# A two-layer hybrid decoder trunk: exchanged row halves in the chunk inversion, and another order and other banks in the recurrence

## The chip, the cores and the metric

The kernel runs on all 8 cores of one Trainium2 chip. The metric is the device time of the slowest core in microseconds (us), as the median of several runs. Each core has a tensor engine (PE, with its weight loads listed apart as PEld), a vector engine (DVE), a scalar engine (ACT), GpSimd (POOL) and a sync engine (SP) that issues the DMA transfers. Products of PE are written to PSUM, which has 8 banks of 512 fp32 columns on 128 partitions; from there DVE or ACT copies them to SBUF.

## The reference, cut to what matters

The trunk has two layers. The first projects the input, feeds a gated linear attention (GLA) and an RWKV-7 mixer, and projects back; the second is a sliding-window attention. The change touches the first layer only. Its recurrence is:

```python
def step(S, inp):                     # RWKV-7, 8 heads of 64
    r_t, w_t, k_t, v_t, a_t, b_t = inp
    sa = jnp.einsum('bhvk,bhk->bhv', S, a_t)
    S = S * w_t[:, :, None, :] + sa[..., None] * b_t[:, :, None, :] + v_t[..., None] * k_t[:, :, None, :]
    return S, jnp.einsum('bhvk,bhk->bhv', S, r_t)
...
S, out = lax.scan(step, S0, (r, decay, k, v, -kk, kk * a))
```

1024 steps are not taken one by one. The sequence is cut into 16 chunks of 64 tokens. Within a chunk the effect of all `sa` on each other is a triangular 64x64 system for each head, whose inverse can be found without knowing the state. Once all inverses are there, the state goes from chunk to chunk with a few products.

## The kernel before

Everything is fp32. The 8 heads lie in 4 pairs (`PAIRS`): of each pair one head fills partitions 0 to 63 and the other 64 to 127. The program of the first layer is a row of blocks, each of which starts on all engines once the block before has ended on all of them:

- `project0` (0 to 278 us): the input projections, bound by PE. Late in it, `diagonal_blocks` (line 493) forms the 16x16 diagonal blocks of the triangular systems in two halves of 8 chunks, and DVE inverts these (lines 816 to 819) while PE projects on.
- `invert_chunks` (279 to 349.8 us): joins the small inverses to 64x64 ones and multiplies them out, two chunks (one even, one odd) to a round, 8 rounds.
- `run_chunks` (349.8 to 438 us): the recurrence, 16 steps, with the GLA chunks woven in.
- `mix_and_out_project` and the whole second layer follow.

**A round of the inversion.** PE makes for each of the two chunks: `u0` (64 columns a product), `xt1` (64), `turn_a` (64), `u1` (64), `y` (128), `a_prod` for a later chunk (128), and `w` (64, two factors). A product has 64 rows of contraction and 64 output partitions, so it fills one of the four quadrants of the 128x128 array. In all of these but `w` the head on the lower partitions writes the lower output partitions and the head on the upper ones the upper, so that two quadrants out of four are used. `w` writes all four combinations of lower and upper: the `rows` of the operands by a product and the other half of the output partitions by the next, the lower rows into one bank and the upper ones into the other. Each fp32 product is recorded as two matmuls and two weight loads, so a group of 16 products reads x32 in the trace. Each stage is followed by a copy or a masked copy of 256 or 512 columns: `keep_xt1`, `keep_at`, `keep_y`, `keep_ab`, `keep_w_even` on ACT, and `join` (levels 0 and 1, which write M0 and M1), `set_x0` (with a transpose), `keep_l`, `keep_w_odd` on DVE. These are written per chunk, so most of them come twice in a round. DVE has three more jobs here that belong to the GLA: a chain of 12 tiny products (`decay_suffix`) in round 1 and one wide product each in rounds 2 and 3. POOL has nothing to do.

**A step of the recurrence.** For step c PE makes `u(c)` from the state; ACT copies it (`keep_u`); PE makes `state(c)` from it; DVE adds the decayed old state to that (line 1398) and so gives the state for `u(c+1)`. Around this chain stand: POOL's `decay_kb` (line 1192, four instructions a chunk into `KBG`, whose turned form the state product needs), DVE's `decay(c+1)` (line 1390), the GLA tiles of chunks 0 to 11 (`turn_gla_tile` and `sum_gla_*` on PE, `keep_gla_tile` on DVE) and from step 6 on the four GLA tail chunks (`attend_gla`, `turn_gla`, `products_gla`, `turn_gla_output`, then `norm_gla` and `gate_gla` on DVE), and the read-out products `r_products`, followed by `keep_r_products` on DVE. What comes after what on each engine is the order of the tuples in `stages((...))`. Each engine takes its instructions strictly in that order, so one that waits holds up all behind it. `project_gla`, at the end of a step from step 12 on, multiplies by the output weights; it needs all four gated GLA chunks. `attend_gla` and `turn_gla_output` share one bank before, which is why `attend_gla` waits for `g_gated`:

```python
def attend_gla(j):
    ...
    after(pe, "g_gated", j - 1)
```

## Time and profile before

| | us |
|---|---|
| median of 3 runs | 549.16 (548.24 to 550.02) |
| the profiled execution, whole | 549.17 |
| its span, slowest core (core 2) | 547.4 |
| PE busy | 496.3 (91% of the span) |
| DVE busy | 355.8 (65%) |
| ACT busy | 274.0 (50%) |
| POOL busy | 116.4 (21%) |
| spans of the 8 cores | 545.0 to 547.4 |

The span runs from the first to the last instruction of a core; 1.8 us of the execution's time lie outside. All cores run the same program. Busy shares are averages over stages with different limits, and matmul times overlap each other by some 0.2 us, so stages are read by the starts of groups of instructions rather than by their durations. The granted clock of PE is 0.976 of the full one over the span of this core; it falls to half in a few short stretches.

### The profile page before, as it was taken

How to read it: one execution, taken by the hardware profiler on the slowest of the kernel's cores; microseconds unless marked ns; L12 is line 12 of the kernel's file. 1: busy time of each engine (PE TensorE's matmuls, PEld its weight loads, DVE VectorE, ACT ScalarE, POOL GpSimd, SP SyncE). 2: the span in 40 equal slices, each digit the busy share in tenths (PEclk: the TensorE clock that was granted, in tenths of full speed). 3: DMA queues.
4: the chain of work that ended last, by engine and by line, in shares of the span. 5: the costliest groups of instructions: out<-in, count | busy, mean ns of one | idle time of the engine just before them, and what ended most of it. 6: DMA issues, size and time to landing. Idle time of an engine off the chain costs nothing. (4 is left out here: it accounts for less than half of the span.)

```text
span 547.4 us, 12872 instructions; the slowest of 8 cores (545.0 to 547.4 us)
## 1 busy us (share of the span) xinstructions
PE 496.3 (91%) x5392; PEld 411.5 (75%) x5392; DVE 355.8 (65%) x719; ACT 274.0 (50%) x513; POOL 116.4 (21%) x107
## 2 busy tenths in 40 slices
PE   0989987999999999999989999788987998999995
PEld 0889765778787778888879999677774654898883
DVE  1654738694966699999945765467674267484462
ACT  3856946677858254631154445566763342213332
POOL 1401000000002331431300000487432000724501
PEclk9999989899999999999999999999987999999999
DMA  8902121222213421221000000350000079578301
GB/s 221 305 2 61 27 67 38 78 78 51 67 38 78 116 79 38 78 77 49 0 5 5 4 4 5 108 205 1 2 2 1 1 222 317 120 232 262 119 1 38
DMA packets 11433, 43.84 MB, mean 80 GB/s; under 512 B 1936, under 2 KB 3056, under 8 KB 10864
## 3 DMA queue, kind: packets, MB, share of 16 engines
q1 hardware_dynamic: 11376, 43.02, 26.0%
q8 instruction: 43, 0.70, 0.5%
q14 instruction: 14, 0.11, 0.1%
HBM read 42.49 MB, written 0.52 MB: 79 GB/s over the span
## 5 line engine op out<-in xcount | busy, mean ns | idle before, releaser
L238 PE MATMUL ps<-HNH,WH 128*128 128x512 f32 (+2 forms) x208 | 69.9, 355 | 6.5 <-ACT VQ L564 6.5
L238 PE MATMUL ps<-HNL,WH 128*128 128x512 f32 (+2 forms) x208 | 68.5, 348 | 0.0
L229 PE MATMUL ps<-HNH,WH 128*128 128x512 f32 (+2 forms) x176 | 62.5, 355 | 0.0
L229 PE MATMUL ps<-HNH,WL 128*128 128x512 f32 (+2 forms) x176 | 61.3, 348 | 0.0
L229 PE MATMUL ps<-HNL,WH 128*128 128x512 f32 (+2 forms) x176 | 61.2, 348 | 0.0
L1192 POOL TENSOR_TENSOR KBG<-BK,G 64x256 f32<-64x256 f32 x60 | 37.4, 642 | 101.9 <-POOLq L885 82.8
L238 PEld LDWEIGHTS ps<-HNH,WH 128*128 128x128 f32 x208 | 40.9, 196 | 16.5 <-issue 10.9
L238 PEld LDWEIGHTS ps<-HNL,WH 128*128 128x128 f32 x208 | 40.9, 197 | 4.6
L241 PE MATMUL ps<-HNH,WL 128*128 128x512 f32 (+2 forms) x208 | 40.3, 336 | 0.0
L229 PEld LDWEIGHTS ps<-HNH,WH 128*128 128x128 f32 x176 | 33.8, 192 | 5.8 <-issue 2.0
L229 PEld LDWEIGHTS ps<-HNL,WH 128*128 128x128 f32 x176 | 33.8, 192 | 4.2
L229 PEld LDWEIGHTS ps<-HNH,WL 128*128 128x128 f32 x176 | 33.9, 192 | 3.9
L241 PEld LDWEIGHTS ps<-HNH,WL 128*128 128x128 f32 x208 | 32.9, 189 | 4.1
L365 POOL TENSOR_TENSOR WL<-WR,WH 128x1024 fp32r<-128x1024 f32 x8 | 20.3, 2542 | 44.9 <-PE ps L229 39.3
L365 POOL TENSOR_TENSOR WL<-SG,WH 128x1024 fp32r<-128x1024 f32 x1 | 2.4, 2377 | 123.4 <-PE ps L229 123.4
L562 ACT ACTIVATE RAW<-ps,par 128x512 f32<-128x512 f32 (+1 forms) x22 | 14.2, 647 | 25.5 <-PE ps L229 25.5
L1398 DVE TENSOR_TENSOR VSU<-VQ,ps 64x256 f32<-64x256 f32 x30 | 12.5, 418 | 21.6 <-PE ps L1224 21.4
L1479 ACT ACTIVATE VSU<-ps 64x256 f32<-64x256 f32 x32 | 12.1, 379 | 28.5 <-PE ps L1224 28.2
L383 PE MATMUL ps<-ident,BK 128*128 128x128 f32 x64 | 10.8, 317 | 15.7 <-DVE BK L670 15.3
L817 DVE TENSOR_TENSOR VQ<-VQ 128x480 f32<-128x480 f32 (+14 forms) x30 | 23.8, 793 | 1.0
L1783 POOL CAST WO1H<-BK 128x1024 fp32r<-128x1024 f32 x8 | 8.5, 1062 | 72.4 <-POOLq L1551 54.6
L365 POOL TENSOR_TENSOR WL<-RAW,WH 128x1024 fp32r<-128x1024 f32 x6 | 15.2, 2530 | 34.7 <-PE ps L229 25.0
(304 smaller groups left out, 1175.3 us busy)
## 6 DMA issues: line engine op xcount, KB each, us to landing
WR<-in_w0t SPq DMA_DIRECT2D x15, 512.0 KB, 3.6
GV<-in_w1t SPq DMA_DIRECT2D x10, 512.0 KB, 5.4
BK<-in_x SPq DMA_DIRECT2D x8, 512.0 KB, 12.0
A<-in_w0t SPq DMA_DIRECT2D x8, 512.0 KB, 3.7
WO<-in_wout SPq DMA_DIRECT2D x1, 4096.0 KB, 17.5
BK<-in_wout SPq DMA_DIRECT2D x1, 4096.0 KB, 24.0
W1B<-in_w1t SPq DMA_DIRECT2D x8, 512.0 KB, 5.6
RAW<-in_w0t SPq DMA_DIRECT2D x6, 512.0 KB, 3.6
```

The costliest lines, as they stand in the source:

```text
L229: last = pe.matmul(out, a, b, start=(k == 0 and i == 0), stop=(k == n - 1 and i == 2))
L238: pe.matmul(out, ah, b, start=(k == 0 and i == 0), stop=False)
L241: last = pe.matmul(out, lows(k)[0], highs(k)[1], start=False, stop=(k == n - 1))
L365: ins = pool.tensor_tensor(WL[:, n % 2], landing(n), WH[:, n % 3].bitcast(F), ALU.subtract)
L383: last = pe.transpose(PS[4 + g % 4][:, j * P:(j + 1) * P], XR[:, 2 * i + j, k * P:(k + 1) * P], ident[:])
L562: act.activation(RAW[:, n % 2, c0 + 1:c0 + 1 + width], bank[:, 0:width], ACT.Copy, scale=mu)
L817: link(dve.tensor_tensor(step[:, :, :, 0:r], step[:, :, :, 0:r], x[:, :, :, r:r + 1].to_broadcast([P, 2, NC, r]), ALU.mult))
L1192: ins = pool.tensor_tensor(KBG[d % 2][rows, :, at_half, :], BK[rows, i, :, cols(d)], G[rows, :, d:d + 1].to_broadcast([C, PAIRS, C]), ALU. ...
L1398: ins = dve.tensor_tensor(of_parity(VS[(c + 1) % 2][rows], e), SD[rows], by_pair(BANK_S, rows), ALU.add)
L1479: ins = act.activation(of_parity(VU[c % 2][rows], e), by_pair(BANK_U, rows), ACT.Copy)
L1783: pool.tensor_copy(high[:, k, :], raw[:, k, :]).then_inc(wo1_split, 1)
```

## The change

1. **Inversion.** Both chunks of a round are handled by one instruction on DVE and ACT: the tiles get a dimension for the two chunks, and the copies read 256 columns of two neighbouring banks at once (512 in all). On PE, `a_prod`, `turn_a`, `u1` and `y` become `crossed`: the odd chunk writes the opposite half of the output partitions, and products of the even and the odd chunk alternate. `u0` and `xt1` stay straight. So that straight ones still match, the odd chunks' tiles between `a_prod` and `u1` hold the two heads of a pair exchanged; in `project0`, `diagonal_blocks` writes the odd chunks exchanged too, even chunks first, with a wait of PE for its own even products between them. `y` is made in two groups of two pairs in two bank pairs, so that `keep_y` starts on the first. The order of a round is new: the next round's `u0` stands between `y` and `w`.
2. **Recurrence.** On DVE `keep_gla_tile` stands ahead of `decay`. `turn_gla_output` writes the bank of `r_products`, no longer that of `attend_gla`: `attend_gla` loses its wait for `g_gated`, `r_products` gets it, and `turn_gla_output` waits for `ar_kept` (the copy of `r_products`). `attend_gla` stands ahead of `r_products`. POOL's last product, on `RT`, waits for the last GLA norm.
3. **Start of the recurrence.** The first two chunks' decayed keys (`decay_kb(0)`, `decay_kb(1)`, eight instructions of POOL) are made during the inversion, in a `KBG` that lives longer, and so is the load of the square root's table on ACT. POOL also sets up M1 (2 instructions that ACT made before).

The core of the diff:

```diff
+                chunks = range(half * NC // 2, (half + 1) * NC // 2)
+                for c in (*chunks[0::2], *chunks[1::2]):
+                    if c == chunks[1]:
+                        last.then_inc(a_prod, 1)
+                        pe.wait_ge(a_prod, 2 * half + 1)
...
+        def _(pool):
+            for _, rows in halves():
+                ins = pool.tensor_copy(M1[rows].rearrange("p u q t -> p (u q) t"),
+                                       ident[rows, rows].unsqueeze(1).to_broadcast([C, STREAMS * PAIRS, C]))
+            ins.then_inc(s["units_m1"], 1)
+            for d in range(2):
+                decayed_keys(pool, KBG, BK, G, d)
...
+            def crossed(bank, lhs, rhs, done, n=C, pairs=range(PAIRS)):
+
+                for i, q in enumerate(pairs):
+                    for u in both:
                         for h, rows in halves():
+                            out = slice((h + u) % 2 * C, ((h + u) % 2 + 1) * C)
+                            last = pe.matmul(psum[out, bank + u, i * n:(i + 1) * n], lhs(u, q, rows), rhs(u, q, rows), start=True, stop=True)
+                last.then_inc(s[done], 1)
...
+            def y(r):
+
+                after(pe, "l_kept", r + 1)
+                after(pe, "at_kept", r + 1)
+                for g, bank in enumerate((BANK_Y, BANK_U)):
+                    crossed(bank, lambda u, q, rows: XT1[rows, u, q], lambda u, q, rows: L[r % 2][rows, u, q], "y_prod", 2 * C,
+                            range(g * PAIRS // 2, (g + 1) * PAIRS // 2))
...
+            for r in range(ROUNDS):
+                join_m1(r)
+                if r + 1 < ROUNDS:
+                    keep_l(r + 1)
+                    join_m0(r + 1)
+                keep_w_odd(r)
+                if r + 2 < ROUNDS:
+                    set_x0(r + 2)
...
             def attend_gla(j):
                 after(pe, "gs_set", 1)
                 after(pe, "g_att_kept", j)
-                after(pe, "g_gated", j - 1)
...
             def turn_gla_output(j):
                 after(pe, "g_norm", j + 1)
-                after(pe, "g_att_kept", min(j + 2, TAILS))
+                after(pe, "ar_kept", j + 1)
                 after(pe, "g_gated", j)
                 for q in R2:
-                    last = pe.transpose(PS[BANK_A][:, (GP + q) * P:(GP + q + 1) * P], GO[:, q], ident[:])
+                    last = pe.transpose(PS[BANK_R][:, q * P:(q + 1) * P], GO[:, q], ident[:])
...
                 after(pe, "ar_kept", j)
+                after(pe, "g_gated", j)
...
             pool.wait_ge(s["staged_r"], TAILS)
+            after(pool, "g_norm", TAILS)
             pool.tensor_tensor(RT[:], RT[:], BK[:, 0, :, T0:T], ALU.mult).then_inc(s["rk"], 1)
```

PE in the inversion, the round that begins with `u1` of the first two chunks. Before (`ABI`, `XT1I` and so on are the tiles named above; `BK,A` is `a_prod`, `ident,A` is `turn_a`, `M1I,YI` is `w`):

```order
L897 MATMUL ps<-XT1I,ABI 64x64 x16
L897 MATMUL ps<-LI,XT1I 64x128 x16
L897 MATMUL ps<-BK,A 64x128 x8
L942 MATMUL ps<-M1I,YI 64x64 x32
L897 MATMUL ps<-XT0I,ABI 64x64 x16
L897 MATMUL ps<-BK,A 64x128 x8
L897 MATMUL ps<-M0I,X0I 64x64 x16
L897 MATMUL ps<-ident,A 64x64 x16
```

And of the change:

```order
L943 MATMUL ps<-XT1I,AB0I 64x64 x16
L943 MATMUL ps<-L0I,XT1I 64x128 x16
L934 MATMUL ps<-XT0I,AB1I 64x64 x16
L995 MATMUL ps<-M1I,YI 64x64 x32
L934 MATMUL ps<-M0I,X0I 64x64 x16
L943 MATMUL ps<-ident,A 64x64 x16
L943 MATMUL ps<-BK,A 64x128 x16
```

The numbers of products are the same. Line 934 is the straight helper and line 943 the crossed one; `u0` has moved ahead of `w`, and `a_prod` to the end.

DVE at the first steps of the recurrence, before:

```order
L1390 TENSOR_TENSOR VQ<-VSU,G 64x256 x2
L1403 COPY KTOK<-ps 128x256
L1404 COPY VTOK<-ps 128x512
L1398 TENSOR_TENSOR VSU<-VQ,ps 64x4x64 x2
L1390 TENSOR_TENSOR VQ<-VSU,G 64x256 x2
```

And of the change:

```order
L1449 COPY KTOK<-ps 128x256
L1450 COPY VTOK<-ps 128x512
L1436 TENSOR_TENSOR VQ<-VSU,G 64x256 x2
L1444 TENSOR_TENSOR VSU<-VQ,ps 64x4x64 x2
L1449 COPY KTOK<-ps 128x256
```

The two copies of a GLA tile now come ahead of the decay of the state.

PE at the end of step 8 and the start of step 9, before (`ident,KTOK` is `turn_gla_output`, `WS,BK` is `r_products`, the first two products on `VQ` are `attend_gla`, `VSU,WS` is `u`):

```order
L1343 MATMUL ps<-ident,KTOK 128x128 x2
L1354 MATMUL ps<-WS,BK 64x64 x16
L1304 MATMUL ps<-VQ 64x64 x4
L1309 MATMUL ps<-ident,VQ 64x64 x4
L1224 MATMUL ps<-VSU,WS 64x64 x8
```

And of the change:

```order
L1388 MATMUL ps<-ident,KTOK 128x128 x2
L1349 MATMUL ps<-VQ 64x64 x4
L1354 MATMUL ps<-ident,VQ 64x64 x4
L1400 MATMUL ps<-WS,BK 64x64 x16
L1270 MATMUL ps<-VSU,WS 64x64 x8
```

`attend_gla` and `r_products` have changed places, ahead of the next `u`.

## Rows read from the trace of the kernel before

**Rows 1.** Busy time by stretch; then PE clock, DMA share, GB/s.
```profile
core 2: us, PE busy (x) PEld busy (x) DVE busy (x) ACT busy (x) POOL busy (x), PEclk, DMA share, GB/s
279.00:350.00 71.00, 67.17 (x2050) 66.07 (x2051) 42.21 (x106) 35.40 (x81) 0.20 (x1) 1.00 0.02 4
...
354.00:358.00 4.00, 3.92 (x47) 3.23 (x48) 1.43 (x3) 2.43 (x5) 3.73 (x8) 0.62 0.89 303
```

**Rows 2.** Timeline, PE, one inversion round: start, us, line, form, count [idle].
```profile
290.90 1.13 PE L897 MATMUL ps<-XT0I,ABI 64*64 64x64 f32 x32
291.83 1.07 PE L897 MATMUL ps<-BK,A 64*64 64x128 f32 x16
...
295.50 1.95 PE L897 MATMUL ps<-LI,XT1I 64*64 64x128 f32 x32
297.25 0.96 PE L897 MATMUL ps<-BK,A 64*64 64x128 f32 x14
...
298.06 1.20 PE L942 MATMUL ps<-M1I,YI 64*64 64x64 f32 x62
299.06 1.13 PE L897 MATMUL ps<-XT0I,ABI 64*64 64x64 f32 x32
```

**Rows 3.** Groups by line, 278 to 350 us: busy, mean ns | idle before, releaser.
```profile
L1064 ACT ACTIVATE YI<-ps 128x512 f32<-128x512 f32 x16 | 9.6, 598 | 13.6 <-PE ps L897 13.6
...
L993 DVE COPY WS<-ps 128x512 f32<-128x512 f32 x8 | 5.5, 685 | 2.7 <-PE ps L942 2.7
```

**Rows 4.** Timeline, ACT, DVE and PE, edges and extras of the inversion.
```profile
278.92 1.70 ACT L1041 ACTIVATE M0I<-ident 64x256 f32<-64x256 f32 x4 [0.29 <-PEq L327]
...
299.41 2.15 DVE L1001 TENSOR_TENSOR small<-small,GG 128x2 f32<-128x2 f32 x11
...
301.97 1.15 PE L897 MATMUL ps<-M0I,X0I 64*64 64x64 f32 x32 [0.91 <-DVE M0I L986]
...
348.81 0.69 DVE L993 COPY WS<-ps 128x512 f32<-128x512 f32 x1 [2.72 <-PE ps L942]
```

**Rows 5.** Timeline, four engines, start of the recurrence.
```profile
349.78 1.28 ACT L1520 ACT_TABLE_LOAD   x1 [0.38 <-PEq L885]
...
349.80 7.78 POOL L1192 TENSOR_TENSOR KBG<-BK,G 64x256 f32<-64x256 f32 x12 [82.82 <-POOLq L885]
...
350.60 1.45 DVE L1390 TENSOR_TENSOR VQ<-VSU,G 64x256 f32<-64x256 f32 x2
...
352.58 0.66 PE L1263 MATMUL ps<-ident,KBG 128*128 128x128 f32 x4 [2.13 <-POOL KBG L1192]
...
358.73 0.69 PE L1224 MATMUL ps<-VSU,WS 128*64 128x64 f32 x16 [0.23 <-DVE VSU L1398]
```

**Rows 6.** Timeline, PE: a wait in step 2, `u(5)` and `u(6)`.
```profile
364.74 0.44 PE L1287 MATMUL ps<-VTOK,KTOK 128*64 128x128 f32 x4 [1.18 <-DVE VTOK L1404]
...
374.88 0.69 PE L1224 MATMUL ps<-VSU,WS 128*64 128x64 f32 x16 [0.20 <-DVE VSU L1398]
...
378.43 0.69 PE L1224 MATMUL ps<-VSU,WS 128*64 128x64 f32 x16 [0.79 <-DVE VSU L1398]
```

**Rows 7.** Timeline, PE, DVE and POOL, steps 9 to 12 of the recurrence.
```profile
400.68 0.45 PE L1304 MATMUL ps<-VQ 64*64 64x64 f32 x8 [1.82 <-DVE SG L1441]
...
407.36 0.69 PE L1224 MATMUL ps<-VSU,WS 128*64 128x64 f32 x16
...
411.84 2.57 DVE L1434 TENSOR_SCALAR KTOK<-KTOK,small 128x128 f32<-128x128 f32 x2
...
411.94 2.39 POOL L1216 TENSOR_TENSOR RT<-RT,BK 128x1024 f32<-128x1024 f32 x1
...
414.34 0.84 DVE L1390 TENSOR_TENSOR VQ<-VSU,G 64x256 f32<-64x256 f32 x2
...
416.44 6.39 PE L1366 MATMUL ps<-WO,SG 128*128 128x512 f32 x8 [0.67 <-DVE SG L1441]
```

**Rows 8.** Timeline, PE, the diagonal blocks of the first half.
```profile
184.76 3.95 PE L493 MATMUL ps<-BK,A 64*64 64x64 f32 x128
```

More of the change, by code:

```diff
@@ L844, in cols, with decayed_keys, invert_chunks @@
     return slice(c * C, (c + 1) * C)
-def invert_chunks(nc, sb, sem, ctx, PS, A0, BK, XB, WS, GK, GG, small, ident, strict, masks, joint_in, next_tables, next_tables_in):
+def decayed_keys(pool, KBG, BK, G, d):
+    for e, rows in halves():
+        for i in range(2):
+            at_half = i if e else 1 - i
+            last = pool.tensor_tensor(KBG[d % 2][rows, :, at_half, :], BK[rows, i, :, cols(d)],
+                                      G[rows, :, d:d + 1].to_broadcast([C, PAIRS, C]), ALU.mult)
+    return last
+def invert_chunks(nc, sb, sem, ctx, psum, A0, BK, XB, WS, GK, GG, small, ident, strict, masks, joint_in, G, KBG, next_tables,
+                  next_tables_in):
     suffix = small[:, 32:32 + GP * NP].rearrange("p (q c) -> p q c", q=GP)
@@ L889, in _ @@
                 sp.dma_start(dst, src).then_inc(next_tables_in, 16)
+        @block.gpsimd
+        def _(pool):
[5 more added lines that the diff above has]
+                decayed_keys(pool, KBG, BK, G, d)
         @block.tensor
         def _(pe):
-            def product(bank, lhs, rhs, done, n=C):
-                for q in range(PAIRS):
-                    for h, rows in halves():
-                        last = pe.matmul(PS[bank][rows, q * n:(q + 1) * n], lhs(q, rows), rhs(q, rows), start=True, stop=True)
-                last.then_inc(s[done], 1)
@@ L946, in _, with straight @@
-            for c in both:
-                a_prod(c)
-            for r in range(ROUNDS):
-                now = [STREAMS * r + u for u in both]
-                coming = [c + STREAMS for c in now if c + STREAMS < NC]
-                for stage, chunks in ((u0, now), (a_prod, coming[:1]), (xt1, now), (turn_a, now), (u1, now), (y, now),
-                                      (a_prod, coming[1:]), (w, now)):
-                    for c in chunks:
-                        stage(c)
+            def straight(bank, lhs, rhs, done):
+                for u in both:
+                    for q in range(PAIRS):
+                        for _, rows in halves():
+                            last = pe.matmul(psum[rows, bank + u, q * C:(q + 1) * C], lhs(u, q, rows), rhs(u, q, rows), start=True, stop=True)
+                last.then_inc(s[done], 1)
@@ new lines, in u0, with xt1 @@
+            def u0(r):
+                after(pe, "xt0_set", r + 1)
+                after(pe, "ab_kept", r + 1)
+                after(pe, "y_kept", 2 * r - 1)
+                straight(BANK_Y, lambda u, q, rows: AB[r % 2][rows, u, q], lambda u, q, rows: XT0[rows, u, q], "u0_prod")
+            def xt1(r):
+                after(pe, "m0_kept", r + 1)
+                after(pe, "y_kept", 2 * r)
+                straight(BANK_U, lambda u, q, rows: X0[rows, u, q], lambda u, q, rows: M0[rows, u, q], "xt1_prod")
@@ new lines, in w @@
+            def w(r):
+                after(pe, "m1_kept", r + 1)
+                after(pe, "y_kept", 2 * r + 2)
+                for u in both:
+                    for q in range(PAIRS):
+                        for i in range(2):
+                            for h, rows in halves():
+                                out = slice((h + i) % 2 * C, ((h + i) % 2 + 1) * C)
+                                last = pe.matmul(psum[out, BANK_W + h, (u * PAIRS + q) * C:(u * PAIRS + q + 1) * C],
+                                                 Y[rows, u, q, 1 - i], M1[rows, u, q], start=True, stop=True)
+                last.then_inc(s["w_prod"], 1)
@@ new lines, in keep_xt1, with keep_at, keep_y @@
+            def keep_xt1(r):
+                after(act, "xt1_prod", r + 1)
+                after(act, "y_prod", 2 * r)
+                act.activation(XT1[:], by_pair(BANK_U), ACT.Copy).then_inc(s["xt1_kept"], 1)
+            def keep_at(r):
+                after(act, "at_prod", r + 1)
+                after(act, "y_prod", 2 * (r - 1))
+                act.activation(L[r % 2][:, :, :, 1, :], by_pair(BANK_Y), ACT.Copy).then_inc(s["at_kept"], 1)
+            def keep_y(r):
+                for g, bank in enumerate((BANK_Y, BANK_U)):
+                    after(act, "y_prod", 2 * r + g + 1)
+                    after(act, "w_prod", r)
+                    pairs = slice(g * PAIRS // 2, (g + 1) * PAIRS // 2)
+                    act.activation(Y[:, :, pairs].rearrange("p u q k t -> p u (q k t)"), banks(bank), ACT.Copy).then_inc(s["y_kept"], 1)
@@ L1120, in run_chunks @@
     KB = [buf(f"KB{i}", [P, PAIRS, P]) for i in range(2)]
-    KBG = [buf(f"KBG{i}", [P, PAIRS, 2, C]) for i in range(2)]
     ART, RF = ([WS[:, 2 * j + i] for j in range(TAILS)] for i in range(2))
@@ L1188, in decay_kb @@
                 after(pool, "kb_turn", d - 1)
[L1189 to L1195 removed]
+                decayed_keys(pool, KBG, BK, G, d).then_inc(s["kbg_set"], 1)
+                pool.wait_ge(s["kbg_set"], d - 1)
             def zero(i):
```

272 lines of the change are left out of this document (115 added, 157 removed).

## The prediction

> **What bounds the kernel now.** Three stretches are touched, so I read the busy time by stretch first, then the timeline of each stretch engine by engine. In the inversion PE has work in 67.2 of 71 us [rows 1], and a round's groups follow each other with hardly a gap: from one `u0` at 290.90 to the next at 299.06 are 8.16 us [rows 2]. DVE and ACT are busy for 42 and 35 us of the 71, POOL for none. So the inversion is bound by PE's group after group, and only there does a cut pay. In the recurrence it is the other way: PE often waits, and what sets the pace is the chain u, copy on ACT, state product, addition on DVE, or whatever stands in front of one of its links. Step 5 takes 378.43 − 374.88 = 3.55 us [rows 6], with nothing in front but the chain itself; I take that as the floor of a step. From step 12 on PE is full with the output product again.
>
> The blocks are separated by a barrier, so what one block gives goes into the sum as a whole, as long as nothing outside arrives late. The output weights are loaded from the start of the recurrence and are not needed before 416 us, so there is room.
>
> **Inversion: the pace of PE.** I read group starts, since durations overlap. Straight, 16 products of 64 columns (recorded x32): 291.83 − 290.90 = 0.93 us, 58 ns each. Straight, 16 products of 128 columns: 297.25 − 295.50 = 1.75 us. `w`, 32 products of 64 columns that go over all four quadrants: 299.06 − 298.06 = 1.00 us, 31 ns each, so nearly twice the rate [rows 2]. If the crossed groups run at the pace of `w`, then `u1` and `turn_a` take 16 × 31 ns = 0.50 us each and `y` and `a_prod` half of 1.75, 0.88 us each. A round is 0.93 × 2 (`u0`, `xt1`) + 0.50 × 2 + 0.88 × 2 + 1.00 (`w`) = 5.62 us of PE, where it was 0.93 × 4 + 1.75 × 2 + 1.00 = 8.2 us.
>
> **Inversion: what is late next.** From the start of `u1` at 0 I follow the new order, with 0.25 us from the last start of a group to the start of its reader and 0.1 us back. `u1` to 0.50, first group of `y` to 0.94. `keep_y` reads it from 1.18 and takes 0.60 [rows 3]; so `u0`, which writes the same banks, starts at 1.88, while PE has only the second group of `y` (to 1.38): a new stall of 0.50 us. `u0` runs to 2.81, `w` to 3.81. M0 must be there for `xt1`: DVE has `join_m1` (0.75 to 1.45, 512 columns out of PSUM at 0.69 as for L993 [rows 3]), `keep_l` (to 2.2), then `join_m0` from 3.05 to 3.75: just in time, 0.03 us. `xt1` to 4.77, `turn_a` to 5.27, `a_prod` to 6.15, and `keep_xt1` is done at 5.6. So a round takes 5.62 + 0.53 = 6.15 us. DVE's sum in a round is six instructions of about 0.7, 4.3 us, and ACT's six of 0.6, 3.6 us: both fit.
>
> The edges. At the start DVE clears X0 (0.5), fills and turns it (1.4), and `u0` begins about 2.1 us into the block, as before; then `keep_l` and `join_m0` (1.4), `xt1`, `turn_a`, `a_prod`, so `u1` of round 0 stands at 278.9 + 6.6 = 285.5. ACT's set-up falls from 8 instructions (two times 1.70 us [rows 4]) to 2 wider ones. The table load of 1.28 us [rows 5] lies on ACT while PE and DVE make `u0` and M0: it costs nothing, and its cover is 1.4 us wide. POOL's two copies and eight decays of about 0.65 us (7.78 / 12 [rows 5]) end near 285.5; M1 is joined at 286.3. The decay chain of 2.15 us on DVE in round 1 [rows 4] makes `join_m1`, then M0 of the next round late; PE waited 0.91 us for it before, I work out 1.1 now. The two wide GLA products fit. Rounds 0 to 6: 7 × 6.15 + 1.1 = 44.1; minus 0.45 since the last round has no `a_prod` ahead; last round to the end of its copies 4.4. End at 285.5 + 44.1 − 0.45 + 4.4 = 333.6, where it was 348.81 + 0.69 = 349.5 [rows 4]. **Inversion: −15.9; I take −15.6** for small waits that I don't see.
>
> Bounds: at best the new stall vanishes, 8 × 0.5 better, −19, but nothing in the order hides it, so I keep −17 as the end. At worst each round loses another 0.4 us to reading two banks at once or to later handovers: −12.5.
>
> Here a rule meets a row. `u0` writes, from both halves of the rows at once, different partitions of one bank, and takes 58 ns a product [rows 2], half of what two after the other would need if `w`'s 31 ns are four at a time. `w` sends the two row halves to different banks; the crossed groups put both row halves of one chunk into one bank, and both banks are in use by all. The Trainium skill (TensorEngine Tiling (Array Packing), section Restrictions and Gotchas) says that different row tiles can't access the same PSUM bank simultaneously. By that rule the crossed groups would not reach the pace of `w`, and the round would stay near its old 8.2 us; the straight groups of this trace speak against it. That result is the first rival.
>
> **Diagonal blocks.** 128 recorded matmuls take 3.95 us [rows 8] and remain 128; the two new waits of PE for its own products cost one emptying of the array each, about 0.2 to 0.3 us by the gap between the last start and its end. DVE's inverses follow later by as much but have 4 us to spare before the block ends. **+0.5** (0 to +0.8).
>
> **Start of the recurrence.** Before, PE waits 2.13 us for `KBG` at 352.58, POOL's twelve instructions last until 357.6, the table load of 1.28 stands in front of the first copy of ACT [rows 5], and in the stretch from 354 to 358 the granted clock is 0.62, between the full 2.4 GHz and 1.2 GHz, after PE had hardly worked [rows 1]. `u(1)` starts at 358.73. Now: `turn_v` at 349.8, `turn_kb` and the tile by 351.7, `u(0)` at 351.8 (ACT's copy of v, 1.19, is the last it waits for), its copy until 353.3, `state(0)` until 354.0; DVE has copied the tile and decays until 354.2 (0.84 alone, 1.45 beside POOL [rows 5, 7]), adds until 355.05, `u(1)` at 355.3: −3.4.
>
> **Tile ahead of decay.** In steps 2 and 4 `state` stood behind a sum that waited over 1 us for the tile copy, 1.18 in step 2 [rows 6]. With the copies first that wait goes. But the decay (0.84 to 1.45) now stands right before the addition: copies 0.28 + 1.05, decay 1.45, addition 0.85 make 3.65, against the floor of 3.55. From `u(1)` to `u(6)` it took 378.43 − 358.73 = 19.7 [rows 5, 6]; now 5 × 3.65 = 18.25: −1.45. Together −4.9 at `u(6)` (−4 to −5.5).
>
> **Steps 6 to 12.** `attend_gla(3)` no longer waits 1.82 us [rows 7]. Against that `r_products(1)` waits for the gate in the place of `attend_gla(2)` and is longer by 0.4; and in step 10 `turn_gla_output(2)` now waits for the copy of `r_products(2)`, behind an addition and a decay on DVE, with `u(11)` queued behind it on PE. I count it through: `u(11)` comes 0.5 us earlier relative to `u(6)` (before: 407.36), less if the clock falls after a PE wait of 2.6 us.
>
> Then the last norm. Before, its second half waits on DVE for POOL's `RT` product and the two take 2.57 us in place of about 0.6 [rows 7]. Now POOL starts only after the norm. But the next on DVE is the decay (0.84), two instructions that read SBUF twice, as POOL's does. The first gets through; the second waits for POOL, as the second half of the norm did, about 2.2 us. Behind the decay stands the copy of `r_products(3)`, and for that `turn_gla_output(3)` now waits, and for it the gate and `project_gla`. So the stall moves and a link is added: `project_gla(0)` comes 0.4 us later relative to `u(6)` than before. The Trainium skill (SBUF — State Buffer, section on who interferes with whom) calls the shared port an exclusive lock for which a product with two SBUF inputs competes with GpSimd's reads; the 2.57 us agree, and it leaves open for this place only who comes first. If DVE's second half came first, `project_gla(0)` would stand 2 us earlier. I take the stall. **Recurrence: −4.9 + 0.4 and 0.2 for the clock = −4.3** (−2 to −8, the lower end with both the stall and the half clock at `project_gla` gone, whose 6.39 us [rows 7] are long for eight matmuls).
>
> **Sum.** 549.2 (the profiled execution, which is also the median) − 15.6 + 0.5 − 4.3 = 529.8 us.
>
> **The rivals.**
> - *Crossed groups don't overlap* (the rule above). Then a round is 8.2 us of PE and the stall of 0.5 comes on top, though the wait of the old rounds goes: inversion about 0, sum near 545.5. For it: the bank pattern isn't that of `w`. Against: the straight groups.
> - *The chain of a round takes over.* PE would have 5.6 us of work but wait for `keep_y`, M0 and `keep_xt1` by 1 us more a round, since DVE and ACT now finish both chunks at once and a chunk no longer covers the other: +8, 538. For it: M0 is ready only 0.03 us ahead. Against: each link was counted from a row.
> - *Slower.* Two row halves in one bank with the other bank shared as well make the crossed products go one at a time: 116 ns each for 64 columns, 219 for 128. A round would be 1.86 + 1.00 + 32 × 0.116 + 32 × 0.219 + 0.5 = 14.1 us, 8 × 5.9 = 47 us more, less the recurrence's 4: near 592. It decides from where the four crossed groups of a round take over 5.7 us together (they take 5.4 straight, 2.8 by my count), as the recurrence's gain is then used up. For it nothing in the trace but that the pattern isn't there; against it `w`.
> - *DVE's decay comes before POOL*: 2 us better, 527.8.
>
> **How the numbers follow.** Forecast, with the decay's order either way: 0.83. No overlap 0.05, chain 0.08, slower 0.03, and 0.01 that it does nothing measurable. The range adds the ends: best −17 + 0 − 8 = 524.2, worst −12.5 + 0.8 − 2 = 535.5; I take 524 to 536, which leaves out the rivals at 538 and above and a little of the forecast's own. Faster by over 0.3% (1.6 us, about what can be told from no change here): 0.94; within 0.3%: 0.02; slower: 0.04.
>
> **What would show it.** Crossed groups of 16 products at 0.50 and 0.88 us between starts, against 0.93 and 1.75, show the overlap; `u1` to `u1` of 6.15 us with one PE wait of 0.5 before `u0`, ended by ACT, shows the round. A recurrence whose `u(1)` stands 5.5 us after the barrier (before 8.9), no wait of PE for `KBG` or the table, and clock 1.00 there, show the start. In steps 1 to 5, DVE's addition following its decay without a gap shows that the decay is the last link. A wait of over 2 us at the last decay and a PE gap before `turn_gla_output(3)` show the moved stall. Wrong would be the whole if crossed groups kept 0.93 us, or if the rounds were uneven.

## The result, and the profile after

| | before | after |
|---|---|---|
| median | 548.97 us (548.24 to 550.02) | 542.66 us (540.31 to 543.70, 4 runs) |
| profiled execution | 549.17 | 540.31 |
| spans of the cores | 545.0 to 547.4 | 532.7 to 538.5 |

The ratio is 0.988, 95% interval 0.985 to 0.991: 1.2% faster, 6.3 us by the medians, where 19.4 us were forecast; 542.7 lies above the range of 524 to 536. The cores have also drifted apart: 5.8 us between the first and the last, where it was 2.4, and the time is that of the last. Some executions of any kernel run in a slower state; the medians in this document take them in, the ratios compare the others alone.

The windows of core 5, the slowest (level with core 0), answer to [rows 1]; the second stretch is the place where the recurrence starts, as far behind the inversion as there.

```profile
core 5: us, PE busy (x) PEld busy (x) DVE busy (x) ACT busy (x) POOL busy (x), PEclk, DMA share, GB/s
276.90:344.00 67.10, 53.39 (x2048) 49.02 (x2048) 37.82 (x63) 30.50 (x52) 6.30 (x10) 0.95 0.02 4
352.00:356.00 4.00, 3.16 (x52) 2.49 (x50) 1.90 (x6) 1.93 (x4) 2.59 (x5) 1.00 0.90 311
```

PE's busy time in the inversion fell from 67.2 to 53.4 us, 13.8 us, yet the stretch got only about 4 us shorter. PE now idles there, and no other engine has come near to full. The timeline of PE for a round of the same core shows where (it answers to [rows 2]):

```profile
286.29 0.70 PE L943 MATMUL ps<-XT1I,AB0I 64*64 64x64 f32 x32
286.77 1.09 PE L943 MATMUL ps<-L0I,XT1I 64*64 64x128 f32 x32
288.25 1.09 PE L934 MATMUL ps<-XT0I,AB1I 64*64 64x64 f32 x30 [0.39 <-ACT YI L1118]
...
289.20 1.13 PE L995 MATMUL ps<-M1I,YI 64*64 64x64 f32 x62
...
291.21 0.52 PE L943 MATMUL ps<-ident,A 64*64 64x64 f32 x22
292.34 0.34 PE L943 MATMUL ps<-ident,A 64*64 64x64 f32 x8 [0.61 <-issue]
292.50 1.08 PE L943 MATMUL ps<-BK,A 64*64 64x128 f32 x32
293.38 0.67 PE L943 MATMUL ps<-XT1I,AB1I 64*64 64x64 f32 x32
...
300.50 0.39 PE L943 MATMUL ps<-ident,A 64*64 64x64 f32 x10 [1.06 <-issue]
```

Group by group the forecast holds: `u1` takes 0.48 us between starts, `a_prod` 0.88, and `u0` waits 0.39 for `keep_y`. But `turn_a` stops after 22 of its records, 0.61 us, and a round later after 19, 1.06 us. The releaser is "issue": no semaphore is missing, and half the group has already run. The view of PE's waits has over the whole inversion of this core (in all, times, longest):

```profile
PE ps L943 <- issue: 5.3, 7, 1.1
...
PE ps L934 <- issue: 1.3, 4, 0.4
```

On the eight cores these pauses make 9 to 12 stops and 5.4 to 6.7 us of idle time. The profile lets each begin at the modelled end of the last matmul. From the start of the last matmul before a stop to the start of the next one it is 8.1 to 9.5 us a core, in 10 to 13 stops; sums of stops further down are counted in this second way. The same view of the kernel before has no wait marked "issue" in the inversion. Counted over all records of PE, waits for semaphores included, the stops lie exactly 256 instructions apart, or a multiple of that, on every core. The view of DMA traffic of core 2 over the same stretch, 285 to 301 us, shows what moves at those times; its second line has 40 slices of 0.4 us:

```profile
GB/s 0 0 0 41 0 0 0 0 0 0 0 0 0 41 0 0 0 0 0 0 0 0 41 0 0 0 0 0 0 0 0 41 0 0 0 0 0 20 0 0
...
q8 instruction: 4, 0.07, 1.8%
```

Four packets of the queue for instructions, each 16,384 bytes, at intervals of 3.6 to 4.0 us. If a packet holds 256 instructions, one takes 64 bytes; over the whole kernel each core gets 43 packets on this queue, room for 11,008, and PE has 11,004 records. In the records of core 2 PE enters a new block of 256 at 285.42, 289.07, 292.59, 296.58, 300.50 and 304.70. A packet starts 0.8 to 1.8 us after the entry, takes 0.9 to 1.3, and the next block is entered 1.3 us after its landing at the earliest. A block so lasts 3.3 to 4.4 us on the eight cores. A round has 512 weight loads and matmuls and some waits, so two blocks: the rounds (from `u1` to `u1`) take 7.1 to 8.2 us but for the last, mean 7.3 to 7.5. This reading, that PE eats its program faster than it is delivered, is what the experiments had to test.

The start of the block, same core, PE, then DVE, then POOL (answers to [rows 4]):

```profile
279.51 1.97 PE L934 MATMUL ps<-XT0I,AB0I 64*64 64x64 f32 x32 [1.53 <-DVE XT0I L1030]
282.38 1.86 PE L934 MATMUL ps<-M0I,X0I 64*64 64x64 f32 x30 [0.90 <-DVE M0I L1043]
...
277.61 1.10 DVE L1022 COPY_PREDICATED X0I<-MK,VQ 128x512 f32<-128x512 int32 x1
278.75 0.71 DVE L1030 STREAM_TRANSPOSE XT0I<-X0I 128x512 f32<-128x512 f32 x1
...
276.87 1.26 POOL L921 COPY M1I<-ident 64x512 f32<-64x512 f32 x2 [11.95 <-POOLq L328]
```

DVE's fill of X0 takes 1.10 us beside POOL's copies (0.78 in the mean of all eight), PE waits 1.53 us, and from 279 to 286 us its clock is granted at the lower level of 1.2 GHz: 1.97 us for `u0`, which takes 1.09 at the full one. Four cores lose the clock there and reach `u1(0)` 9.4 to 9.5 us after the first product; four have the same wait, keep the clock and reach it after 6.9.

The copies (groups by line, inversion) are as forecast, and answer to [rows 3]:

```profile
L1118 ACT ACTIVATE YI<-ps 128x512 f32<-128x512 f32 x16 | 8.7, 594 | 3.0 <-PE ps L943 3.0
...
L1054 DVE COPY WS<-ps 128x512 f32<-128x512 f32 x8 | 5.5, 692 | 4.4 <-PE ps L995 4.4
```

The recurrence on core 2, whose clock is full at its start (timeline; `u(1)`, a decay and its addition, `u(5)`, `u(6)`, then steps 10 to 12; answers to [rows 5, 6, 7]):

```profile
344.27 0.63 PE L1302 MATMUL ps<-ident,VQ 128*128 128x128 f32 x4 [1.07 <-PEq L912]
...
349.83 0.69 PE L1270 MATMUL ps<-VSU,WS 128*64 128x64 f32 x16 [0.20 <-DVE VSU L1444]
...
350.72 0.85 DVE L1436 TENSOR_TENSOR VQ<-VSU,G 64x256 f32<-64x256 f32 x2
...
352.27 0.85 DVE L1444 TENSOR_TENSOR VSU<-VQ,ps 64x256 f32<-64x256 f32 x2 [0.69 <-PE ps L1270]
...
363.84 0.69 PE L1270 MATMUL ps<-VSU,WS 128*64 128x64 f32 x16 [0.21 <-DVE VSU L1444]
...
367.39 0.69 PE L1270 MATMUL ps<-VSU,WS 128*64 128x64 f32 x16 [0.78 <-DVE VSU L1444]
...
394.80 0.41 PE L1388 MATMUL ps<-ident,KTOK 128*128 128x128 f32 x2 [2.20 <-issue]
...
400.02 2.90 DVE L1436 TENSOR_TENSOR VQ<-VSU,G 64x256 f32<-64x256 f32 x2
400.27 2.35 POOL L1262 TENSOR_TENSOR RT<-RT,BK 128x1024 f32<-128x1024 f32 x1 [0.82 <-DVE KTOK L1480]
...
403.74 0.41 PE L1388 MATMUL ps<-ident,KTOK 128*128 128x128 f32 x2 [3.75 <-issue]
...
404.99 5.02 PE L1412 MATMUL ps<-WO,SG 128*128 128x512 f32 x8
```

Here "issue" stands ahead of a group's first record and hides a wait for several semaphores: at 403.74 `turn_gla_output(3)` waits for the copy of `r_products(3)`, which stands on DVE behind the decay of 2.90 us. Cut into pieces, mean of the 8 cores (us):

| | before | after | slowest core after |
|---|---|---|---|
| inversion, first product to last | 69.7 | 64.4 | 66.2 |
| recurrence, from there to `u(15)` | 86.5 | 80.9 | 83.9 |

### The profile page after: what moved, and what is told of

Its sections match the earlier page's. It is cut to its first block and busy times, and to the rows that moved or that the text cites. A ratio compares the mean times of both kernels' runs of the same rounds, so it can differ in the third digit from the quotient of the medians.

```text
span 538.5 us, 12712 instructions; the slowest of 8 cores (532.7 to 538.5 us)
## 1 busy us (share of the span) xinstructions
PE 479.8 (89%) x5392; PEld 394.0 (73%) x5392; DVE 351.4 (65%) x678; ACT 267.3 (50%) x483; POOL 117.3 (22%) x109
## 5 line engine op out<-in xcount | busy, mean ns | idle before, releaser
L239 PE MATMUL ps<-HNH,WH 128*128 128x512 f32 (+2 forms) x208 | 68.3, 347 | 6.5 <-ACT VQ L570 6.5
L239 PE MATMUL ps<-HNL,WH 128*128 128x512 f32 (+2 forms) x208 | 67.1, 341 | 0.0
L230 PE MATMUL ps<-HNH,WH 128*128 128x512 f32 (+2 forms) x176 | 62.5, 355 | 0.0
L230 PE MATMUL ps<-HNL,WH 128*128 128x512 f32 (+2 forms) x176 | 61.2, 348 | 0.0
```

Of the source, the lines that this page charges most:

```text
L230: last = pe.matmul(out, a, b, start=(k == 0 and i == 0), stop=(k == n - 1 and i == 2))
L239: pe.matmul(out, ah, b, start=(k == 0 and i == 0), stop=False)
```

## The experiments

Two theories for the rounds. **Supply**: PE lacks instructions; what counts is their number, and columns cost nothing until they take longer than a block takes to arrive. **Conflict**: crossed products hinder each other or the copies, and the stops are its sign. A third cause, the wait and the clock at the start, is separate. In the expectations A, where it stands, is the reading of the trace given above, and C the conflict. Numbers below are medians, and the ratios are to before on the same chip: 548.5 us beside the change again, `turn_a` straight, no crossing and merged `w`; 548.8 beside the start, the two parts alone and the moved stall; 549.8 beside the wide products and the three runs at the end.

**The change again**, as the measure of its neighbours.

> The changed kernel itself once more, on the chip of the next three, as their reference. In its first trace PE stopped in the middle of a group, without any wait of the program, always 256 PE instructions after the last such stop, and an instruction transfer of 16,384 bytes (256 of 64 bytes) ran each time. Theory S (supply): PE gets its instructions in pieces of 256, one piece every 3.6 to 4.1 us at best, whatever they are; a round has 512, so it can't be shorter than 7.2 to 8.2 us. Theory C (conflict): crossed products collide in PSUM with each other or with the readers of the banks, and PE stands still for that. Both expect the first result again: 542 to 543 us, rounds of 7.1 to 8.2 us, 9 to 13 stops in mid-group per core.

541.28 us, ratio 0.985 (0.981 to 0.990). Its rounds are a little shorter than in the first trace, mean 7.1 to 7.4 us, and two cores lose the clock at the start.

**More columns' time, as many instructions**: `turn_a` straight. This kernel multiplies by a block of zeros there and leaves the transposed part out, so its output is wrong and only its time is of use. (Operands are cut to `...` in this edit and some below.)

```diff
-                crossed(BANK_Y, lambda u, q, rows: A0[...], lambda u, q, rows: ident[rows, rows], "at_prod")
+                straight(BANK_Y, lambda u, q, rows: A0[...], lambda u, q, rows: ident[rows, C:] if rows.start == 0 else ident[rows, 0:C], "at_prod")
```

> turn_a, in which most stops fall, goes straight instead of crossed: the same number of PE instructions, 0.45 us more work a round. It multiplies by a block of zeros, so the transposed part of the systems is left out and the output is not the reference's. Theory S: rounds stay at 7.1 to 8.2 us, the stops get shorter by about 0.45 us each second piece, the time is that of the change within 1 us. Theory C: the stops of 0.6 to 1.3 us in turn_a go, rounds fall by 0.4 to 0.8 us, the time by 3 to 6 us.

539.81 us, ratio 0.984 (0.981 to 0.987), the same as the change within the intervals. PE's work per round is 0.45 us longer and the rounds stay (mean 7.2 to 7.5); the stops fall to 4.1 to 5.8 us a core. Timeline of PE, core 2, the same place in two rounds:

```profile
293.86 0.39 PE L934 MATMUL ps<-ident,A 64*64 64x64 f32 x6 [0.17 <-issue]
...
301.10 0.50 PE L934 MATMUL ps<-ident,A 64*64 64x64 f32 x10 [0.24 <-issue]
```

The slower group fills the stop. So that crossing is free to be given up here, and it isn't what makes the stops.

**No crossing at all**, all else as in the change.

```diff
-                            out = slice((h + u) % 2 * C, ((h + u) % 2 + 1) * C)
+                            out = rows
```

> Everything of the change but the crossing: all groups straight, odd chunks not exchanged, the same order, banks, widths and instruction count, the correct result. PE's own work is 8.2 us a round, plus the wait for keep_y. Theory S: stops gone or nearly (8.2 us of work take longer than two pieces take to come), rounds 8.2 to 8.7 us, so the crossing is worth only 0.6 to 1.2 us a round here: 5 to 9 us slower than the change, about as slow as the kernel before plus 0 to 2 less the recurrence's gain. Theory C: the stops are gone as well, so this run alone doesn't tell them apart; under C the crossed kernel without its stops would stand at 6.15 us a round.

551.30 us, ratio 1.004 (1.002 to 1.006): 10 us worse than the change. The groups have their old pace again, for `a_prod` and `u1` 1.75 and 0.93 us (timeline, core 2), and a stop still comes:

```profile
294.03 1.92 PE L943 MATMUL ps<-BK,A 64*64 64x128 f32 x32
295.78 1.10 PE L943 MATMUL ps<-XT1I,AB1I 64*64 64x64 f32 x32
296.71 1.92 PE L943 MATMUL ps<-L1I,XT1I 64*64 64x128 f32 x32
...
303.26 0.50 PE L943 MATMUL ps<-ident,A 64*64 64x64 f32 x10 [0.94 <-issue]
```

That was not expected: the rounds take 8.4 to 9.9 us but for the last, not 8.2 to 8.7, and have 3 to 7 us of stops a core, though two blocks of 4 us would fit. The wide groups lie together, so blocks of 5.4 us take turns with short ones of 2.9 to 4.5. Some short ones of 2.9 us pass without a stop, mostly in the first rounds; why others don't stays open. Crossing overlaps, and is worth 10 us.

**Fewer instructions in `w`**: one product over all 128 output partitions for two; `y` reads its two factors in reversed order where needed.

```diff
-                        for i in range(2):
-                            for h, rows in halves():
-                                out = slice((h + i) % 2 * C, ((h + i) % 2 + 1) * C)
-                                last = pe.matmul(psum[out, BANK_W + h, ...], Y[rows, u, q, 1 - i], M1[rows, u, q], ...)
+                        for h, rows in halves():
+                            last = pe.matmul(psum[:, BANK_W + h, ...], Y[rows, u, q].rearrange("p k t -> p (k t)"), M1[rows, u, q], ...)
```

> w takes both factors as one stationary operand of 128 columns (the moving operand of y reads its two factors in the other order where needed), so 16 products of 64x128 in place of 32 of 64x64: the same result, about the same PE time (0.93 for 1.00 us by the straight pace), 64 PE instructions fewer of 512. Theory S: a round falls in proportion, from 7.5 to about 6.6 us, 6 to 8 us in all. Theory C: nothing of the stops goes, at most 0.1 us a round, under 1 us in all.

536.52 us, ratio 0.978 (0.975 to 0.981). No stop on any core, but rounds of 7.2 us, because the merged `w` is slow (timeline, core 2):

```profile
295.14 2.00 PE L994 MATMUL ps<-M1I,YI 64*128 64x64 f32 x32
297.07 1.09 PE L934 MATMUL ps<-M0I,X0I 64*64 64x64 f32 x30
```

1.93 us for 16 products, 121 ns each, where 0.93 was expected and 32 products over a quadrant take 1.0. Fewer instructions take the stops away, but this run changed PE's work too and so does not separate the theories by itself.

**Fewer instructions, the same columns and waits**: `u0`, `xt1` and `u1` as 8 products of 128 columns, 416 instructions a round for 512. Half of the products of these groups are left out and others stand in their place, so the inverses are wrong and only the time is of use. Of the three edits one is shown:

```diff
-                straight(BANK_Y, ..., lambda u, q, rows: XT0[rows, u, q], "u0_prod")
+                wide(BANK_Y, ..., lambda u, q, rows: XT0[rows, u, q:q + 2].rearrange("p q t -> p (q t)"), "u0_prod")
```

> The change with u0, xt1 and u1 made as 8 products of 128 columns each in the place of 16 of 64: the same columns and the same waits, but 96 fewer instructions of PE in a round (416 for 512). It leaves out half of these products and puts others in their place, so the joined inverses are not computed; only the time is of use. Supply theory (PE cannot get a block of 256 instructions in less than some 3.5 to 4.0 us): 416 instructions are 1.63 blocks, 5.7 to 6.5 us a round, so the rounds fall from 7.1-7.5 to 6.2-6.5 us (the work and the copies set about 6.2), the stops in mid-group fall from 7-10 us a core to under 2, and the time is 7 to 10 us under that of the change, about 533. Rival (the chain over ACT and DVE or crossed products that hinder each other make the rounds 7.1 or more): columns and handovers are unchanged, so the rounds stay at 7.1 or more and the time at 541.

532.42 us, ratio 0.970 (0.967 to 0.972). Timeline of PE, core 2:

```profile
294.25 0.66 PE L951 MATMUL ps<-XT1I,AB1I 64*64 64x128 f32 x16
294.69 1.17 PE L951 MATMUL ps<-L1I,XT1I 64*64 64x128 f32 x32
296.16 0.98 PE L942 MATMUL ps<-XT0I,AB0I 64*64 64x128 f32 x14 [0.31 <-ACT YI L1127]
...
300.10 0.39 PE L951 MATMUL ps<-ident,A 64*64 64x64 f32 x10 [0.57 <-issue]
...
301.19 0.61 PE L951 MATMUL ps<-XT1I,AB0I 64*64 64x128 f32 x14
```

Rounds without a stop take 6.0 to 6.1 us, near the forecast's 6.15; the mean is 6.3 to 6.6, with 3 to 7 stops and 2 to 4 us a core (under 2 was expected). The inversion takes 55 to 59 us in place of 61 to 66 in the two traces of the change. What PE computes in time is the same: the groups take as long as before (0.44 us from `u1` to `y`, 0.48 in the change), and the copies and waits are unchanged. The number of instructions has changed, so it is what held the rounds. Conflict falls: all four crossed groups are there. That the number counts by way of the delivery rests on where the stops fall: in this run and all others that have them they lie multiples of 256 instructions apart, to within one record.

**The start**: POOL's copies wait for DVE's fill of X0, and PE makes `turn_a(0)` first (into the banks of `w`), while it would wait.

```diff
+            after(pool, "x0_set", 1)
...
             a_prod(0)
+            turn_a(0)
             u0(0)
             xt1(0)
-            turn_a(0)
             a_prod(1)
```

> Only the first 8 us of the inversion differ from the change: POOL starts on M1 and the decayed keys after DVE has filled X0, and the first turn_a comes ahead of u0 (into the banks of w), so that PE is not without work for 1.5 us. The correct result. In the change, the first u0 stands 2.63 us after the block's first product, behind a fill of X0 that took 1.10 in place of 0.75 us, and on half of the cores the clock fell at that point to 1.2 GHz for 6.8 us and u1 of round 0 came 2.5 us later. Theory A (the gap lets the clock fall): the first u0 comes 0.3 us sooner, no core shows the low clock there, u1 stands 6.4 us after the start on every core (6.9 or 9.5 before), and the slowest core's time falls by 2 to 3 us. Theory B (the clock falls there for what comes before, the end of the projection, whatever the gap): some cores still show it, under 1 us is gained.

536.35 us, ratio 0.978 (0.976 to 0.981). All 8 cores reach `u1(0)` after 6.2 us (6.4 expected), none with a low clock there. By the ratios that is some 4 us under the change, where 2 to 3 were expected; the intervals of both, 1.3 and 2.3 us either way, cover the difference. The two edits were made together, so which of them keeps the clock is not shown. PE and DVE, core 5:

```profile
280.33 0.67 PE L944 MATMUL ps<-ident,A 64*64 64x64 f32 x32
281.71 1.15 PE L935 MATMUL ps<-XT0I,AB0I 64*64 64x64 f32 x32 [0.72 <-DVE XT0I L1032]
...
280.16 0.76 DVE L1024 COPY_PREDICATED X0I<-MK,VQ 128x512 f32<-128x512 int32 x1
```

The fill takes 0.76 us instead of 1.10; in the run with the old recurrence below, where POOL makes only the two copies and no decays, it still takes 1.10, so it is the copies that slow it.

**Parts alone.** The old inversion with the new recurrence and its early start (the edit cut to its core and set against the change):

```diff
-                for c in (*chunks[0::2], *chunks[1::2]):
...
+                for c in chunks:
...
-            def crossed(bank, lhs, rhs, done, n=C, pairs=range(PAIRS)):
...
+            def product(bank, lhs, rhs, done, n=C):
...
+                for q in range(PAIRS):
+                    for h, rows in halves():
+                        last = pe.matmul(PS[bank][rows, q * n:(q + 1) * n], lhs(q, rows), rhs(q, rows), start=True, stop=True)
```

> The inversion and the diagonal blocks of the kernel before with the recurrence of the change, its early keys and its early table load. The correct result. If the parts add up: against the kernel before, the inversion stays at 69.7 us, the recurrence is 3 to 7 us shorter (first step 3.3, steps 1 to 5 2.1, steps 6 to 12 0 to -2 depending on the clock, the output products after them 1.5), together 4 to 6 us faster. If the early keys disturb the old inversion by the port they share with DVE, the first rounds show it by over 1 us.

543.55 us, ratio 0.990 (0.987 to 0.993): −5.3 us against before. Inversion 69.6 to 69.8 on all cores, spans within 3 us. And the new inversion with the old recurrence:

```diff
-            for d in range(2):
-                decayed_keys(pool, KBG, BK, G, d)
-            act.activation(small[:, 8:9], ident[:, 0:1], ACT.Sqrt)
...
+            decay_kb(0)
+            decay_kb(1)
...
-                    last = pe.transpose(PS[BANK_R][:, q * P:(q + 1) * P], GO[:, q], ident[:])
+                    last = pe.transpose(PS[BANK_A][:, (GP + q) * P:(GP + q + 1) * P], GO[:, q], ident[:])
```

> The inversion of the change with the recurrence of the kernel before, no early keys, no early table. The correct result. If the parts add up: 1 to 4 us faster than the kernel before, with the inversion at 62 to 66 us and the first state step 9.9 us after it as before. DVE's fill of X0 has POOL's two copies beside it but not the decays; if it is the decays that lengthen it to 1.10 us, it takes 0.75 here and the first u0 comes 0.35 us sooner; if it is the copies, nothing changes there.

544.75 us, ratio 0.992 (0.990 to 0.995): −4.1. The two sum to −9.4 us; the change again gave −7.2, with an interval of −5.7 to −10.3, so the runs don't show that the parts fail to add up. The cores lie 12 us apart in this trace, 3 with the old inversion.

**The moved stall**: the decay no longer stands between the last norm and the copies that wait.

```diff
-                        (norm_gla, LAST if g - 2 == LAST else -1, TAILS),
-                        (keep_gla_tile, c + 1, TILES), (decay, c + 1, NC - 1),
-                        (keep_r_products, r if r > 1 else -1, TAILS), ...
+                        (keep_gla_tile, c + 1, TILES), (keep_r_products, r if r == 2 else -1, TAILS), (decay, c + 1, NC - 1),
+                        (norm_gla, LAST if g - 2 == LAST else -1, TAILS),
+                        (keep_r_products, r if r > 2 else -1, TAILS), ...
```

> The change with two moves on DVE in the recurrence: at step 10 the copy of r_products stands ahead of the decay, at step 11 the decay stands ahead of the last norm. The correct result. In the change PE stands still for 2.2 us ahead of turn_gla_output(2) and 3.75 us ahead of turn_gla_output(3), the latter since the decay waits 2 us for POOL's product on RT and the copy of r_products stands behind it. If that chain is the cause: the first wait falls by 0.85, the second by 2.5 to 3 us, u(6) to the output products falls from 37.6-38 to 34 to 35 us, 2.5 to 4 us faster than the change. If something else holds turn_gla_output (POOL, or ACT's root): under 1 us.

534.19 us, ratio 0.974 (0.970 to 0.978), some 7 us under the change, where 2.5 to 4 were expected. `u(6)` to the output product takes 34.3 to 34.8 us where it took 37.5 to 40.5; the whole recurrence is some 5 us shorter in the mean of the cores. Timeline, core 2, DVE, POOL and PE:

```profile
397.16 1.42 DVE L1436 TENSOR_TENSOR VQ<-VSU,G 64x256 f32<-64x256 f32 x2
...
399.46 2.35 POOL L1262 TENSOR_TENSOR RT<-RT,BK 128x1024 f32<-128x1024 f32 x1 [1.17 <-DVE KTOK L1480]
...
400.12 0.41 PE L1388 MATMUL ps<-ident,KTOK 128*128 128x128 f32 x2 [1.46 <-DVE KTOK L1480]
```

The decay is done before POOL starts, and PE waits 1.46 us for the last turn, not 3.75.

**Together.** Start, order of the norm and merged `w`; the same without the merge; and with the merge for the odd chunk alone (480 instructions a round).

```diff
+                        for i in range(2 - u):
+                                out = slice(0, P) if u else slice((h + i) % 2 * C, ((h + i) % 2 + 1) * C)
```

> Three edits on top of the change, each run alone before: w as 16 products over all 128 output partitions (448 instructions a round), POOL's copies held back and turn_a(0) ahead of u0(0) at the start, and the norm's second half behind the decay of step 11 with the copy of r_products(2) ahead of it. If the three gains add up (-4.8, -4.9 and -7.1 us against the change): 524 to 525 us. If they share what they gain, since the time is that of the slowest core and part of each gain was that no core lies behind in PE's clock: 528 to 531. Rounds uniform at 7.2 us, no stops in mid-group, u1(0) at 6.2 us on all cores.

> As the one before, but with w as in the change (32 products, 512 instructions a round). Rounds 7.1 to 7.5 us with stops of 7 to 10 us a core, different from core to core. If w's merge is worth something beyond the start (uniform rounds), this is slower than the one before by 1 to 3 us: 530 to 532. If the merged w gives only what the start gives, the two are alike.

> As the last, with w merged for the odd chunk of a round alone: 480 instructions a round, 24 products in w, some 0.97 us in the first half by the full merge's 120 ns a product and 0.5 in the second: PE work of 6.65 us a round. Supply theory: 480 instructions are 1.875 blocks of 3.5 to 4.0 us, 6.6 to 7.5 us a round, with stops of 2 to 5 us a core: the rounds come to 6.9 to 7.2 and the time is that of the full merge or up to 2 us under it. Rival (stops come from something in w, not from the number of instructions): no stops at 6.65 us a round, 4 us under the full merge.

532.38 (530.68 to 533.95), 533.58 (532.50 to 534.66) and 533.37 us (532.37 to 533.63), ratios 0.969, 0.971 and 0.970. All three beat both kernels by far, and can't be told apart. The mean rounds are 7.2, 7.2 to 7.5 and 7.2 to 7.5 us, with no stops, 7.0 to 9.9 and 2.4 to 3.8 us of them a core. With 480 instructions PE still stops, 3 to 7 times a core, as supply has it; the rival, no stops at 6.65 us a round, falls. The gains share more than I expected (528 to 531). The trace of the first shows what one execution lost: seven cores end at 523.4 to 528.0, one at 532.2, and that one stopped in its first state product, timeline of PE, core 5:

```profile
349.04 0.45 PE L1271 MATMUL ps<-VSU,KB 128*64 128x64 f32 x8
351.55 0.45 PE L1271 MATMUL ps<-VSU,KB 128*64 128x64 f32 x8 [2.06 <-issue]
353.26 1.12 PE L1271 MATMUL ps<-VSU,WS 128*64 128x64 f32 x16
```

2.06 us in mid-group, an instruction packet on its way from 349.05 to 350.27, and behind it 3.4 us at the lower clock. Stops of 0.6 to 2.1 us at the same place of PE's program stand on one or two cores of the change, of merged `w`, of the start, of the moved stall and of the second run here. What sets them off was not tested; the output weights' load of 4 MB runs at that time.

## Why the prediction failed

The step that failed is "a round takes 5.62 + 0.53 = 6.15 us". It counts PE's products and who waits for whom, and takes for granted that PE always has its next instruction: the sum has no term for the delivery. From the first `u1` to the last were to be 44.1 − 0.45 = 43.65 us and took 52.5 on core 5 (7 × 7.50). The products themselves were sized right, and where no stop falls into a round with fewer instructions, it takes 6.0 to 6.1.

For the profiled execution (540.31, forecast 529.8) by pieces of core 5: rounds +8.8; start of the inversion +2.8 (9.4 after the first product, forecast 6.6); its last round +0.6, less the 0.3 taken for small waits; recurrence +1.6; the inversion began 2.5 us earlier than in my sum and the rest was 0.5 shorter, cores differing by that much in before too. +10.5 in all.

- *Crossed groups at the pace of `w`*: right, 0.48 and 0.88 us against 0.50 and 0.88. The rule of the Trainium skill (TensorEngine Tiling (Array Packing), section Restrictions and Gotchas) that row tiles can't use one PSUM bank at the same time, by which the round would have kept 8.2 us, is not borne out: in a crossed group both row halves write one bank, on different partitions, at the 30 ns a product that `w` takes with a bank for each half, and taking the crossing away costs 10 us.
- *The new stall of 0.50 before `u0`*: right, 0.34 to 0.39, ended by ACT. PE never waits for M0 in the rounds, for which 0.03 us were left; nor does the 1.1 us for the decay chain show as a wait of PE.
- *The start*: wrong by size. I wrote "as before" for `u0` at 2.1 us; it came at 2.63, the wait of 1.53 us was there to be seen in that sum, and what it can do to the clock (+2.5 us on four cores) was not weighed.
- *Diagonal blocks*: right. +0.28 us in the first half (128 records in 4.23 us against [rows 8]), +0.6 with the second.
- *Start of the recurrence*: right, `u(1)` 5.56 us after the barrier (349.83 − 344.27), forecast 5.5; no wait for `KBG` or the table. On three cores the clock falls there still, +1.1 us.
- *Tile ahead of decay*: `u(1)` to `u(6)` takes 17.6 us, forecast 18.25. That the decay would be the last link was wrong for three of the five steps: at 352.27 the addition waits 0.69 us for PE's sum; in steps 2 and 4, which have a decay of 1.21 us, it follows without a gap. −2.1, not −1.45.
- *The moved stall*: right, decay 2.90 us beside POOL where 0.84 to 0.85 is its own time, +2.06 for a forecast of 2.2. The Trainium skill (SBUF — State Buffer, section on who interferes with whom) has the shared port as an exclusive lock; the 2.90 and 2.35 us side by side agree. From `u(6)` to the first output product, forecast as 0.4 us longer than before (38.0), it took 37.5 to 38.0 us on five cores and 39.1 to 40.5 on three that lose the clock on the way. What I did not do was to ask what it costs to leave the stall there: the run of the moved stall shows some 7 us with the waits that surround it.
- *Recurrence*: −5.6 in the mean of the cores for a forecast of −4.3, but −2.7 on the slowest.
- *Rivals*: the chain of a round was priced at 538, the nearest, but by another mechanism; beyond the stall before `u0`, ACT and DVE are not what PE waits for in the rounds. That uneven rounds would be the sign of an error was written down, and they are uneven.

A warning stood in the trace of before: by the same count its blocks of 256 instructions took 3.2 to 4.8 us, two to a round. 6.15 us a round with all instructions kept asks for 3.1 us a block, less than any of them took. That this could not be had was not to be seen there, as no stop marked "issue" was in that inversion.

## What to carry to other kernels

When a change makes PE's groups shorter and keeps their number, count instructions a microsecond as well as columns. On this kernel single blocks of 256 PE instructions ran in as little as 2.6 us behind a slow one of 5.5, but over four in a row no trace has less than 13.6 us, 3.4 us a block, and the change's rounds came to 3.7 us a block; what is cut below that comes back as stops marked "issue" in the middle of a group. The remedy is fewer and wider products, not faster ones, if the wider ones keep their pace (merged `w` did not). On eight cores look at the spread too: the time is that of the last, and one stop or one stretch at the lower clock on one core can take what the other seven have gained.

## What the runs showed of the hardware

- PE's instructions come in packets of 16,384 bytes on a queue of their own, 43 of them for 11,004 records, and all 81 stops in the inversion of the change lie multiples of 256 instructions apart. Its blocks lasted 3.3 to 4.4 us, and the stops cost 5.4 to 6.7 us of idle time a core. The slack of a slow block was passed on at times (2.6 us behind 5.5 without a stop with merged `w`) and at times not (stops behind blocks of 5.4 us in the uncrossed kernel).
- Products of 64 rows on all 128 output partitions took 121 ns each, though the two row halves write different banks; of the same work cut into quadrants 32 take 1.0 us, 31 ns each.
- At the end of the wait of 1.53 us for `u0` the granted clock went from 2.4 to 1.2 GHz on four of eight cores of one execution and stayed on the other four; with a wait of 0.72 us it fell on none.
- Beside two POOL copies of 64x512 a masked copy of DVE took 1.10 us, without them 0.76.
